# Products of ones on TensorE in the opening of a decoder layer, and two constants made first

**Trace summary.** The page is one execution under the profiler, slowest core; times in us unless marked ns, Lnnn a source line. Parts: engine busy times, 40 slices in busy tenths (PEclk is TensorE's granted clock), DMA queues, the critical chain, the costliest instruction groups (busy, mean ns, idle before and its releaser), DMA issues.

```text
span 1070.9 us, 15963 instructions
## 1 busy us (share of the span) xinstructions
PE 933.7 (87%) x6660; PEld 627.2 (59%) x6660; DVE 476.9 (45%) x801; ACT 327.0 (31%) x650; POOL 53.9 (5%) x82
## 2 busy tenths in 40 slices
PE   6999999999999999999999999767678587677484
PEld 4788478995579999988878754223223223232121
DVE  5999965667677445656565411201102020202023
ACT  4143155566476245554444431000000000000003
POOL 2601400010100000000000000000000000000000
PEclk9999999999999999999999999978878788888688
DMA  9672450345462744524699789999999999999994
GB/s 271 140 187 76 153 196 2 120 142 170 136 210 99 303 161 155 206 80 158 245 368 355 297 354 407 429 430 427 428 427 426 427 430 426 425 429 428 428 419 152
DMA packets 82051, 297.69 MB, mean 278 GB/s; under 512 B 20013, under 2 KB 29961, under 8 KB 67516
## 3 DMA queue, kind: packets, MB, share of 16 engines
q1 hardware_dynamic: 79652, 289.33, 70.0%
q0 software_dynamic: 2112, 7.28, 2.0%
q10 hardware_dynamic: 216, 0.06, 0.0%
HBM read 286.76 MB, written 9.90 MB: 277 GB/s over the span
## 4 chain that ended last, share of the span: by engine, by line
PE 68%; DMA 24%; SPq 2%; ACT 2%; DVE 2%; issue 1%; POOL 1%; DVEq 0%; ACTq 0%; POOLq 0%
DMA ring<-in_w_exp_down_dram 12%; PE bank L1474 7%; PE bank L2204 7%; DMA ring<-in_w_exp_gate_dram 7%; PE bank L1459 6%; DMA ring<-in_w_exp_up_dram 5%; PE bank L1856 5%; PE bank L1857 5%; PE bank L1858 5%; PE bank L2222 4%; PE bank L2250 3%; PE bank L1483 3%; PE bank L1747 2%; PE bank L1646 2%; PE bank L1867 2%; PE bank L1868 1%
## 5 line engine op out<-in xcount | busy, mean ns | idle before, releaser
L2204 PE MATMUL bank<-ring,work 128*32 128x512 f32 x704 | 138.5, 700 | 67.8 <-DMA work<-in_w_exp_up_dram 23.2
L2204 PEld LDWEIGHTS bank<-ring,work 128*32 128x32 f32 x704 | 34.6, 127 | 153.3 <-issue 120.4
L1856 PE MATMUL bank<-ops,usplit 128*128 128x320 f32 x368 | 114.6, 311 | 1.1 <-DVE usplit L2722 1.1
L1857 PE MATMUL bank<-ops,usplit 128*128 128x320 f32 x368 | 114.0, 310 | 0.0
L1858 PE MATMUL bank<-ops,usplit 128*128 128x320 f32 x368 | 113.9, 310 | 0.0
L2222 PE MATMUL bank<-ring,work 128*32 128x512 f32 x416 | 68.0, 721 | 40.6 <-DMA ring<-in_w_exp_down_dram 28.3
L2722 DVE TENSOR_TENSOR usplit<-ring,usplit 128x2048 fp32r<-128x2048 f32 x31 | 71.0, 2290 | 52.9 <-ACT usplit L1145 52.9
L3049 DVE TENSOR_TENSOR work<-bank,g 128x512 f32<-128x512 f32 x7 | 4.8, 692 | 200.6 <-PE bank L2250 200.6
L2204 PE MATMUL bank<-work 128*32 128x512 f32 x304 | 85.4, 694 | 0.0
L1474 PE MATMUL bank<-work,ring 128*128 128x320 f32 (+1 forms) x304 | 77.4, 412 | 0.0
L1145 ACT ACTIVATE usplit<-ring 128x2048 fp32r<-128x2048 f32 x32 | 61.5, 1921 | 40.5 <-PE bank L1858 31.6
(11 more groups left out here) (504 smaller groups left out, 1600.8 us busy)
## 6 DMA issues: line engine op xcount, KB each, us to landing
ring<-in_w_exp_down_dram SPq DMA_DIRECT2D x20, 2048.0 KB, 20.0
ring<-in_w_exp_gate_dram SPq DMA_DIRECT2D x18, 2048.0 KB, 16.0
ring<-in_w_exp_up_dram SPq DMA_DIRECT2D x16, 2048.0 KB, 19.7
ring<-in_w_in_dram SPq DMA_DIRECT2D x11, 2048.0 KB, 9.7
work<-in_w_exp_up_dram SPq DMA_DIRECT2D x8, 2048.0 KB, 28.6
work<-in_w_exp_gate_dram SPq DMA_DIRECT2D x6, 2048.0 KB, 22.1
ring<-in_w_exp_gate_dram SPq DMA_DIRECT2D x11, 1024.0 KB, 7.4
ring<-in_w_glu_dram SPq DMA_DIRECT2D x4, 2048.0 KB, 8.7
```

The source lines that it names most:

```text
L1856: nc.tensor.matmul(b[:, 0:T], wh, hi_[:, k], start=(k == 0), stop=False)
L1857: nc.tensor.matmul(b[:, 0:T], wh, lo_[:, k], start=False, stop=False)
L2204: ins = nc.tensor.matmul(psum[part][ES * x:ES * (x + 1), :], xs[i % 2][:, kk, x], wt[x][:, k], start=(kk == 0), stop=(kk == KT - 1))
```

**Starting point.**

| what | value |
|---|---|
| median of three runs | 1075.21 us |
| span of the profiled execution | 1070.9 us |
| TensorE busy | 933.7 us, 87% |
| VectorE busy | 476.9 us, 45% |
| ScalarE busy | 327.0 us, 31% |
| GpSimd busy | 53.9 us, 5% |
| chain that ended last | TensorE 68%, DMA 24% |
| TensorE's granted clock, 0 to 60 us | 1.00 in every stretch |
| issue of x, sample rows | at 1.33 us, 6.3 us to landing |
| TensorE's first wait | 7.8 us, for GpSimd's last constant |
| TensorE's longest waits from 45 to 560 us | 1.7, 1.1 and 0.7 us, once each |

**Reference program.**

```python
def rms_norm(x, g):
    xf = x.astype(jnp.float32)
    y = xf * lax.rsqrt(jnp.mean(xf * xf, axis=-1, keepdims=True) + NORM_EPS)
    return (y * g.astype(jnp.float32)).astype(x.dtype)
...
    proj = hn @ w_in
    z, xbc, dt_raw, u5, gate_a, gate_b = jnp.split(proj, IN_PROJ_SPLITS, axis=-1)
```

**Modification.** TensorE no longer waits for all constants, but for identity and ones alone, which GpSimd now makes first and announces on a semaphore of their own (`turner`). Then it multiplies ones by ones eight times into a spare bank, and after the transposes sixteen times into columns of the bank of `rx` that nobody reads. ScalarE and VectorE also wait for `turner` in place of `consts` at their start, and for `consts` later. No result of the products of ones is used.

```diff
-            for v, c in ((ident, 0.0), (ones, 1.0), (upto, 1.0), (before, 1.0), (half2, 0.0)):
+            q(pool.memset(ident[:, :], 0.0))
+            pool.affine_select(out=ident[:, :], in_=ident[:, :], compare_op=ALU.not_equal, fill=1.0, base=0, pattern=[[-1, P]],
+                               channel_multiplier=1).then_inc(s["turner"], 1)
+            pool.memset(ones[:, :], 1.0)
+            pool.memset(ss[:, :], 1.0).then_inc(s["turner"], 1)
+            for v, c in ((upto, 1.0), (before, 1.0), (half2, 0.0)):
                 pool.memset(v[:, :], c)
...
-            pool.memset(ss[:, :], 1.0)
...
-            keep(ident[:, :], [[-1, P]], 0, 1, 1.0, ALU.not_equal)
+            pool.wait_ge(s["turner"], 2)
...
-            act.wait_ge(s["consts"], 1)
+            act.wait_ge(s["turner"], 2)
             sqrt_table()
...
+            act.wait_ge(s["consts"], 1)
             got(act, "rx")
...
-            pe.wait_ge(s["consts"], 1)
+            pe.wait_ge(s["turner"], 2)
+
+            def warm(out, times):
+                for _ in range(times):
+                    nc.tensor.matmul(out, ones[:, :], ones[:, :], start=True, stop=True)
+
+            warm(psum[7][:, 0:P], 8)
             par = take("par")
...
             for k in (6, 7):
                 rows_of_x(psum[k], k)
             b = take("rx")
+            pe.wait_ge(s["consts"], 1)
+            warm(b[:, T:T + P], 16)
             pe.wait_ge(s["diag"], 1)
...
-            dve.wait_ge(s["consts"], 1)
+            dve.wait_ge(s["turner"], 2)
             dve.wait_ge(s["ld_par"], 16 * 4)
...
             TS(var[:, 0:NC], ss[:, 0:NC], 1.0 / D, EPS, ALU.mult, ALU.add).then_inc(s["var"], 1)
+            dve.wait_ge(s["consts"], 1)
             got(dve, "par")
```

More of the change, by code:

```diff
@@ L266 @@
     "ld_vec ld_par ld_x ld_mem ld_small ld_s5 ld_b ld_st0 ld_st1 ld_st2 ld_st3 ld_k0 ld_k1 ld_k2 ld_v0 ld_v1 ld_v2 ld_h ld_fin "
-    "dve act pool consts rows ss var rs0 xn s5w s5c s5par bmat btab rtab rot hprev sls ctab kbd xc convout "
+    "dve act pool turner consts rows ss var rs0 xn s5w s5c s5par bmat btab rtab rot hprev sls ctab kbd xc convout "
     "u5_out u5_in "
```

**Predicted.** TensorE was taken to bound the kernel; the first projection ending near 22.7 instead of 25.34 us gains 2.6 us, about 1 if the pace falls back. Counting on 2 us gave 1073.2 us, range 1069.8 to 1076.6.

**Outcome.** The edit hardly moved the run time (+0.14%).

The changed kernel took 1075.99 us (median of 20 runs, 1074.51 to 1077.44), the kernel before 1074.63 us in the runs beside it (1072.26 to 1076.33, 20 runs). The ratio is 1.0014, 95% interval 1.0008 to 1.0019: about 1.4 us slower.

The account below looks back on a forecast made before the run.

Parts of the forecast that it names:

- the sixteen later ones cost about 3.5 us: Ahead of rx: 32 records at 0.11 us each from 12.74 us; rx begins near 16.2 but ends at 16.9, as before.
- VectorE starts unchanged: After rx: VectorE's 3.76 us of products still start at 17.43 us, and the first projection starts at about 18.4.
- the eight raise the pace of the transposes: Opening: eight early products, at most 4.8 us from about 2 us, bring the 26 transposes above their slow 0.28 us each.
- savings carry to the end: From 7.76 us on TensorE's work is unbroken, so microseconds saved there before 25 us should reach the kernel's end.
- the prediction's slower case: Opening: pace not raised, the sixteen take 5 us or more, first projection ends near 26.7, about 1077 us; no separate chance.
- Starting TensorE before all constants are ready gains nothing: At the start: an earlier TensorE buys almost nothing, as constants are done at 7.72 us and x lands at about 7.6.

**Why the prediction was wrong.**

**What was forecast.** 1073.2 us, 2 us saved, on the strength of four steps: TensorE bounds the opening, so what it saves carries to the end; eight early products raise its pace, so that the transposes run quickly; the sixteen later ones cost about 3.5 us that the transposes and rx, the product which spreads the row factors, give back, so that VectorE starts unchanged; the first projection then ends at 22.7 instead of 25.34 us. Measured were 1075.99 against 1074.63 us, 1.4 us slower. That this lies inside the stated 1069.8 to 1076.6 us is owed to the width of the range and not to the mechanism.

**The main cause.** The sixteen later products stand ahead of rx, on the path of both TensorE and VectorE, and cost more than they give. With them taken out and all else kept the kernel took 1071.94 us, 4.05 us less. In the trace they take 5.00 us. What the quick pace gives back behind them is smaller: rx took 0.82 instead of 1.78 us, and from its end to the projections behind the first one passed 6.15 us (20.81 to 26.96) instead of 8.25 (16.93 to 25.18). That is 3.06 us, and the path began 0.16 us earlier, so TensorE is 5.00 - 3.06 - 0.16 = 1.78 us late behind the first projection. VectorE, which waits for rx too, is late by 3.94 us.

The 4.05 us are not the price of the sixteen alone. With them and without the eight the kernel took 1075.99 us, 1.5 us over the kernel before (ratio 1.0019); with the eight and without them 2.6 us under it (0.9979); with neither as the kernel before (1.0005). So the sixteen cost about 1.5 us by themselves, and where they stand the gain of the eight is gone as well. How they undo it no trace shows.

**The step that failed first: the eight raise the pace of the transposes.** They did not in any of the four traces that have them. They were over at 5.56 us, TensorE idled for 2 us, and the 26 transposes took 7.39 us as ever. So the sixteen began at 14.99 us and not at 12.74, where the prediction had them, and took 5.00 us and not 3.5. With the eight left out and the sixteen kept the time was the same, 1075.99 us. Even a longer run would not have saved the step: with twenty early products the transposes began at the quick pace (0.57 us for three instead of 0.91), but the granted clock fell to 0.50 at about 12.4 us, while the transposes were still running, and stayed there until about 22.6. Before the change, too, 7.4 us of transposes had not quickened.

The Trainium skill, page "TensorE: Matmul & The Clock Gate", section "Part 1: The HAM clock gate", says that the array is held at half of 2.4 GHz by default and that activity releases it. The traces agree with the two levels: in the kernel before, the first projection's records follow each other in 0.53 us early, and those of the projections behind it in 0.27 us.

**The step that failed with it: VectorE starts unchanged.** Its products with the row factors began at 21.37 instead of 17.43 us. VectorE works almost without a pause up to the S5 input table that TensorE needed at 67.33 us before the change; the table was then done at 66.67, 0.66 us ahead. In the changed kernel it was done at 71.09, 4.4 us later, while TensorE was only 1.8 us late, so TensorE waited for 2.1 us, and the granted clock then fell to 0.50 for some 3.5 us, which cost 1.9 us more.

**The step that was too simple: savings carry to the end.** The kernel before has a wait near 78 us for data that go through device memory and back; the table of the profile before lists it (1.7 us), and the prediction left it out. Profiled a second time, the unchanged kernel waited 2.10 us there, its clock fell to 0.50 behind the wait, and 128 records took 5.48 instead of 3.93 us; its span was 1073.0 instead of 1070.9. A TensorE that comes earlier waits longer: six profiled executions, of kernels without the sixteen, came to this place between 77.52 and 78.62 us, and five of them went on between 79.48 and 79.90 (the sixth at 80.75); the earliest to come, with twenty early products, was the last of the five to go on. Behind this place a delay does stay: from the start of the projections of the memory values, at 105 to 110 us, to the end eight of the nine profiled executions took 965.5 to 966.6 us.

**How the 1.4 us come about.** Against the second profile of the kernel before, the changed one is 1.8 us late at the first projection, loses 2.1 + 1.9 us at VectorE's table, and is spared 2.1 + 1.55 us at the wait near 78 us: 1.8 + 4.0 - 3.65 = 2.15 us. The projections of the memory values begin at 108.94 against 106.89, 2.05 us later. The timed difference is 1.36. So in this pair of executions what is left is mostly the first projection's own delay, as the prediction's slower case had it (first projection near 26.7, about 1077 us). The prediction gave that case no chance of its own: its 12 in 100 were for a time more than 0.3% slower, and 1077 us is 0.2%.

**What was right.** Starting TensorE before all constants are ready gains nothing: x lands at about 7.6 us, when the constants are nearly done, and the new order without any products took 1074.86 us, ratio 1.0005 (0.9995 to 1.0015).

**What stays open.** The kernel with the eight alone is 2.6 us quicker than the kernel before (ratio 0.9979, 0.9970 to 0.9989), and the one without products is not, so the eight do gain something when the sixteen are away. Both its profiled executions showed a slow opening; that the others reached the quick pace early is inferred from their lower mean granted clock (0.926 to 0.930 in eight of eleven, median 1071.64 us, against 1073.43 in the other three), not seen. The traces are single executions, and in the changed kernel and four of its variants they were slower than the median, by 1.0 to 2.8 us; how often TensorE waits for VectorE's table, or pays for it in clock, in the other executions is not shown. A kernel with eight products behind the last transposes in place of the sixteen, meant to make TensorE late and VectorE on time, took 1078.28 us; its profiled execution had a new wait of 2.04 us, and so it did not separate the two delays.

**What to carry to other kernels.**

Work put in only to raise an engine's clock has to end before the path needs the engine: here eight products ahead of the data were worth 2.6 us, while sixteen between two steps cost 1.5 us alone and 4 us beside the eight. Before such work is put on a path, look which other engine waits behind it and how much slack that engine's next result has. And compare more than one profile when the effect looked for is under half a per cent: one execution of the same kernel lost 1.9 us more than another at one place.

**What the runs showed of the hardware.**

A wait of TensorE of 2.04 to 2.4 us cost nearly twice its length in five of the traces, since the granted clock fell to 0.50 within about a microsecond of its going on and stayed there for some three and a half; the price was 1.5 to 1.9 us on top of the wait. It does not always do so: in the kernel without any products a wait of 2.13 us at the same place brought no fall (128 records in 3.93 us).

A granted clock of 1.00 in the opening says nothing there. The first projection's records took 0.53 us each while it read 1.00 in the kernel before, and as much in the kernel with twenty early products, where it read 0.50 at the same time after a recorded fall. The first change that a trace records is a rise, at 22.7 us in both profiles of the kernel before, at 17.5 in the changed one and at 5.6 with the twenty; ahead of it the reading is 1.00 without a record. The pace of like records tells the level there. Two weight loads of the first projection, kernel before (timeline):

```profile
20.18 0.34 PEld L1530 LDWEIGHTS bank<-work,ring 128*128 128x128 f32 x1 [0.20 <-issue]
20.71 0.34 PEld L1530 LDWEIGHTS bank<-work,ring 128*128 128x128 f32 x1 [0.20 <-issue]
```
